# The band mask of the sliding-window group, moved from a VectorE add into a TensorE product

## The chip, the cores and the metric

The kernel runs on one core of a Trainium2 chip. The metric is the device time in microseconds (us) of one execution, as the median of several runs.

## What is computed

Two decoder layers on 512 tokens of width 1024. Each layer has an input projection, two attention groups side by side, an output projection and a squared-ReLU MLP. The change touches the second group alone, sliding-window attention with sinks (8 query heads, 2 key heads, blocks of 128 queries against 256 keys):

```python
s = jnp.einsum('bnqkgd,bnskd->bnkgqs', qb, kb).astype(jnp.float32) * scale
mask = (diff >= 0)[None] & (diff < WINDOW)[None] & (k_abs >= 0)
s = jnp.where(mask, s, NEG)
m = jnp.maximum(jnp.max(s, axis=-1, keepdims=True), sink)
p = jnp.where(mask, jnp.exp(s - m), 0.0)
probs = p / (jnp.sum(p, axis=-1, keepdims=True) + jnp.exp(sink - m))
o = jnp.einsum('bnkgqs,bnskd->bnqkgd', probs, vb.astype(jnp.float32))
```

The first group, stick-breaking attention, runs between the steps of the second one and shares all engines with it.

## The kernel before, in words

Every engine runs its own program. All of them walk one list of steps, `ORDER` (line 103), written out by hand; a step is a word of letters and a number (`WS4`), each engine does its part of the steps that concern it, in this order, and semaphores tie the engines together. An engine that waits holds up everything behind it in the list. The list runs once per layer in the attention part; after it come the rest of the output projection and the MLP.

All matrix products are done with operands split in a high and a low half (fp32r), so that one product of the mathematics is three on TensorE. ScalarE makes the high halves (`split`, line 503, for weights), GpSimd or VectorE the low ones.

The steps of the sliding-window group, with n from 0 to 7 (two pairs of head groups times four blocks; blocks 0 and 4 have 128 keys instead of 256):

- `WS` (PE, L387): scores of four heads into the PSUM tile `W`, twelve products with 64 rows of contraction (one half of the array each), 256 or 128 columns wide.
- `WK` (DVE, L893): adds the band mask `band` (0 or -1e30) to `W` and writes `probs` in SBUF. It then releases `W` (`w_drained`).
- `WM` (DVE, L901, L903, L905): maximum over the keys from `probs`, then two small operations on 4 columns.
- `WE` (ACT, L611, L613): four exponentials in place in `probs`, each with its sum, and one of the sinks.
- `WN` (DVE), `WT` (PE, L397, transposes into `W`), `WH` (ACT), `WL` (DVE), `WA` (PE, L411, probabilities times values), `WO` (ACT), `WD` (DVE), `MH` and `ML` (norm and split of the output).

`W` has one user at a time: `WS`, `WT`, the transposes of values `VT` (PE, L370; values of tiles 2, 8, 9, 14 and 17) and the norms take it in the order of the list, and each waits on `w_drained` until the one ahead has been read out. In the list `VT9` stands between `WS2` and `WE2`, and `VT14` between `WS4` and `WE4`.

Of the first group these steps are named below: `BS` (PE, L425 and L427: scores, with a mask that is put into PSUM by a product of the identity `ident_r` with `strict`), `BX` (PE, L437), `BA` (PE, L450), `BE` (ACT), `BO` (ACT, L600), `XE` and `XH` (ACT, L590, L595) and `XL` (POOL, L723). `T` and `U` (PE, L328 to L330) are the input projection, `TE` and `TL` (DVE, L833 and L852) its read-out and low halves; `CL` (POOL, L675) makes the low halves of weights.

Of the kernel before, what the change touches and what calls it, by code (L numbers as in the profile page):

```python
# [102 lines left out]
ORDER = """  # L103
T0 U0 NA0 NAD0 NAE0 NAF0 CH3 TE0 TH0 T1 U1 TE1 TL0 TH1 T2 CL3 TL1 CH4 BS0 U2 T3 U3 TE2 CL4 T4 CH5 BE0 CH6
BP0 VT2 BH0 BL0 BX0 CL5 VH2 TE3 VL2 XE0 CL6 U4 TE4 XH0 TH3 CH7 T5 CL7 U5 TL3 XL0 TH4 TL4 BS1 BE1 TE5 CH8 T6
TH5 BP1 BA0 U6 BH1 TL5 WS0 T7 TE6 BL1 WK0 TH6 BX1 TL6 CL8 WM0 U7 WE0 WN0 XE1 T8 TE7 CH9 TH7 XH1 CL9 BO0 WT0
WH0 TL7 BD0 WL0 CH10 BS2 WS1 U8 WK1 WM1 XL1 T9 CL10 BE2 WE1 TE8 VT8 BP2 CH11 WN1 VH8 VL8 BA1 BO1 BD1 U9 CH12
WT1 WA0 CL11 BH2 BL2 T10 WO0 WH1 WL1 BX2 XE2 XH2 WS2 WD0 WK2 WM2 U10 MH0 BS3 TE9 ML0 XL2 CH13 VT9 WE2 VH9
VL9 T11 CL12 BA2 BE3 BO2 WN2 TE10 BP3 CL13 CH14 U11 WT2 BD2 BH3 CL14 WA1 TH10 TE11 WO1 TL10 CH15 T12 WD1 U12
WH2 TH11 BL3 BX3 WL2 MH1 CL15 WS3 TE12 WK3 CH16 XE3 XH3 TL11 XL3 T13 ML1 WM3 U13 TE13 BA3 BS4 BO3 T14 WE3  # L110
U14 WN3 CH17 BE4 TH12 BD3 WT3 WA2 T15 BP4 WO2 TL12 U15 WH3 WD2 BH4 TH13 TE14 BL4 BX4 MH2 XE4 CL16 TL13 XH4
CL17 WL3 XL4 ML2 WS4 WK4 WA3 VT14 WM4 WE4 VH14 BS5 T16 WO3 TE15 WD3 BE5 U16 MH3 WN4 VL14 WT4 WH4 BP5 WL4 T17
TH15 BH5 TL15 ML3 WS5 BL5 CH18 WK5 CH19 TE16 WM5 TH16 U17 GH0 BA4 BO4 GL0 BD4 WE5 BX5 XE5 WA4 WO4 TL16 WN5
CL18 XH5 WT5 XL5 WD4 WH5 BS6 WL5 GH1 MH4 ML4 WS6 BA5 BE6 BO5 WK6 WM6 BP6 BD5 BH6 BL6 WA5 WE6 WO5 WN6 WD5
CH20 WT6 WH6 MH5 BX6 WL6 CL19 TE17 ML5 WS7 XE6 WA6 XH6 WK7 WM7 BS7 WO6 WD6 WE7 MH6 XL6 WN7 GL1 WT7 BE7 WH7
CH21 ML6 BP7 WL7 CL20 BH7 WA7 WO7 BL7 VT17 VH17 WD7 VL17 BX7 MH7 NW0 ML7 CL21 NWD0 NWE0 BA6 GH2 XE7 XH7 OS0
OS1 NWF0 OE0 OS2 XL7 BO6 BD6 CH22 OE1 BA7 OS3 OE2 BO7 OS4 OE3 BD7 OE4 OS5 NS0 GL2 CL22 CH23 CL23 OS6 OE5
NSD0 OS7 CH24 GH3 GL3 OE6 OE7 CL24 NSE0 NSF0
# [68 lines left out]
def build(nc, x_in, positions, weights, gains_in, sinks_in, inv_freq_in, out):  # L187
    with ExitStack() as ctx:
# [34 lines left out]
        minus_tri = sb("minus_tri", [P, P], F32R)  # L223
        minus_one = sb("minus_one", [P, P], F32R)
        strict = sb("strict", [P, P], F32R)
        band = sb("band", [P, 2 * P])
        gains = sb("gains", [P, GAINS * DEPTH + KC])
        sinks = sb("sinks", [P, DEPTH * SWA_HEADS])
        gain = sb("gain", [P, GAINS + KC])
# [90 lines left out]
        def _(pe):  # L320
# [25 lines left out]
            with pe.Fori(0, DEPTH) as l:  # L346
                for step, n in STEPS:
# [24 lines left out]
                    elif step == "WS":  # L372
# [6 lines left out]
                                TL_USE["TL", TILE_OF["swq", 2 * pair + 1]], TL_USE["TL", TILE_OF["swk", 0]]))  # L379
                        k0, at0 = (b - 1, 0) if b else (0, P)  # L380
                        for i in range(2):
                            for g in range(KV_HEADS):

                                half = slice(g * DH, (g + 1) * DH)
                                dst = W[:, g, i * 2 * P + at0:(i + 1) * 2 * P]
                                for f, (ql, kl) in enumerate(((0, 0), (0, 1), (1, 0))):
                                    mm = pe.matmul(dst, qsw[half, i, ql, b * P:(b + 1) * P],  # L387
                                                   ksw[half, kl, k0 * P:(b + 1) * P], start=f == 0, stop=f == 2)
                        mm.then_inc(w_full, 1)
                    elif step == "WT":  # L390

# [103 lines left out]
        def _(act):  # L495
# [51 lines left out]
            with act.Fori(0, DEPTH) as l:  # L547
                for step, n in STEPS:
# [25 lines left out]
                    elif step == "BE":  # L574

                        act.wait_ge(z_full, l * SB_HEADS + n + 1)
                        if n:
                            act.wait_ge(sb_alo, l * SB_HEADS + n)
                        act.activation(work[:, :], Z[:, 0:Z_ALL], ACT.Abs)
                        act.drain()  # L580
                        act.activation(work[:, :], work[:, :], ACT.Exp, scale=-1.0)
                        act.drain()
                        act.activation(work[:, :], work[:, :], ACT.Ln, bias=1.0).then_inc(sb_ln, 1)
                    elif step == "BH":
                        act.wait_ge(sb_sp, l * SB_HEADS + n + 1)
                        act.activation(sp[:, 0], work[:, :], ACT.Identity).then_inc(sb_hi, 1)
                    elif step == "XE":

                        act.wait_ge(zx_full, l * SB_HEADS + n + 1)
                        act.activation(work[:, :], Z[:, 0:Z_ALL], ACT.Exp).then_inc(z_drained, 1)  # L590
                    elif step == "XH":
                        act.drain()
                        if n:
                            act.wait_ge(o_full, l * O_USES + O_USE["BA", n - 1] + 1)
                        act.activation(at[:, 0], work[:, :], ACT.Identity).then_inc(sb_ahi, 1)  # L595
                    elif step == "BO":

                        act.wait_ge(o_full, l * O_USES + O_USE["BA", n] + 1)
                        a, b = n % 2 * DH, (1 - n % 2) * DH
                        act.activation(other[a:a + DH, :], O[b:b + DH, :], ACT.Identity).then_inc(o_moved, 1)  # L600
                    elif step == "GH":
                        act.wait_ge(sb_o, l * PAIRS + n + 1)
                        if n == 0:
                            act.wait_ge(tile_done, l * DENSE + IN_TILES + CREDIT)
                        act.activation(mix_sb[:, 0, n], o[:, n % 2], ACT.Identity,
                                       scale=gain[:, KC + n:KC + n + 1]).then_inc(mb_hi, 1)
                    elif step == "WE":
                        act.wait_ge(swa_max, l * SWA_STEPS + n + 1)
                        at0 = 0 if n % NB else P
                        for i in range(4):  # L610
                            act.activation(probs[:, i, at0:], probs[:, i, at0:], ACT.Exp, bias=small[:, 0, i:i + 1],  # L611
                                           accum_out=small[:, 3, i:i + 1])
                        act.activation(small[:, 2, :], small[:, 1, :], ACT.Exp).then_inc(swa_exp, 1)  # L613
                    elif step == "WH":
                        act.wait_ge(w_full, l * W_USES + W_USE["WT", n] + 1)
                        kb = 0 if n % NB else 1
                        if n:
                            act.wait_ge(o_full, l * O_USES + O_USE["WA", n - 1] + 1)
                        act.activation(pt[:, 0, kb:], W[:, kb:], ACT.Identity).then_inc(pt_hi, 1)
                    elif step == "WO":  # L620

# [48 lines left out]
        def _(pool):  # L670
# [14 lines left out]
            def constant(dst, value, fill, compare, base, step, channel):  # L685
# [59 lines left out]
        def _(dve):  # L745
# [64 lines left out]
            with dve.Fori(0, DEPTH) as l:  # L810
# [4 lines left out]
                for step, n in STEPS:  # L815
# [68 lines left out]
                    elif step == "GL":  # L884
# [178 lines left out]
```

## Time and profile before

| | |
|---|---|
| median of 3 runs | 1345.56 us (1344.0 to 1346.63) |
| span of the profiled execution (first to last instruction) | 1343.2 us; the page gives no other time for this execution |
| PE busy | 1220.6 us, 91% of the span |
| DVE, ACT, POOL busy | 722.7, 545.8 and 554.2 us |
| mean granted TensorE clock | 0.939 of 2.4 GHz |
| L893, the masked copy | 16 times, 17.4 us busy |
| L901, the maximum | 16 times, 17.4 us busy |

The attention part of layer 0 lies from about 40 to 300 us of the span, that of layer 1 from about 690 to 950 us; the MLPs behind them are the stretches in which PE is never idle. A granted clock of 1.0 is 2.4 GHz, of 0.5 it is 1.2 GHz; a value between tells how much of a stretch ran at either. Times of a row count from the start of the span.

### The profile page before, as it was taken

How to read it: one execution, taken by the hardware profiler on the slowest of the kernel's cores; microseconds unless marked ns; L12 is line 12 of the kernel's file. 1: busy time of each engine (PE TensorE's matmuls, PEld its weight loads, DVE VectorE, ACT ScalarE, POOL GpSimd, SP SyncE). 2: the span in 40 equal slices, each digit the busy share in tenths (PEclk: the TensorE clock that was granted, in tenths of full speed). 3: DMA queues.
4: the chain of work that ended last, by engine and by line, in shares of the span. 5: the costliest groups of instructions: out<-in, count | busy, mean ns of one | idle time of the engine just before them, and what ended most of it. 6: DMA issues, size and time to landing. Idle time of an engine off the chain costs nothing.

```text
span 1343.2 us, 16565 instructions
## 1 busy us (share of the span) xinstructions
PE 1220.6 (91%) x5498; PEld 996.3 (74%) x5498; DVE 722.7 (54%) x912; ACT 545.8 (41%) x793; POOL 554.2 (41%) x249
## 2 busy tenths in 40 slices
PE   2989896798999999999998999859899999999994
PEld 2767785677888888888867877647688888888883
DVE  7576868788532222222548578777854222222246
ACT  4445556524423313223443554763433242332332
POOL 5334312245454444444542232313455445444453
PEclk9988987698999999999999989969999999999997
DMA  3211201011232322222221110001033232223222
GB/s 134 79 37 47 74 16 32 32 63 54 90 113 90 109 94 94 95 93 95 93 81 47 48 64 32 32 17 63 32 98 116 86 106 98 94 96 103 85 91 94
DMA packets 29296, 101.25 MB, mean 75 GB/s; under 512 B 3632, under 2 KB 3632, under 8 KB 29232
## 3 DMA queue, kind: packets, MB, share of 16 engines
q1 hardware_dynamic: 27936, 98.33, 22.0%
q10 hardware_dynamic: 1296, 2.13, 0.4%
q8 instruction: 34, 0.56, 0.2%
q14 instruction: 30, 0.25, 0.1%
HBM read 98.34 MB, written 2.10 MB: 75 GB/s over the span
## 4 chain that ended last, share of the span: by engine, by line
issue 60%; POOL 33%; POOLq 4%; DVE 2%; DMA 0%; PE 0%; DVEq 0%; ACT 0%; SPq 0%; ACTq 0%
POOL w L675 31%; POOLq L683 3%; POOL stage L723 2%; DVE sin L787 1%; DVE xa L764 1%; POOLq L673 0%; DVE x L1007 0%; DMA inv_freq<-in_inv_freq 0%; PE W L492 0%; DVE acc L802 0%; POOLq L681 0%; POOLq L730 0%; DVEq L803 0%; DVE work L749 0%; DVE rms_a L758 0%
## 5 line engine op out<-in xcount | busy, mean ns | idle before, releaser
L675 POOL TENSOR_TENSOR w<-raw,w 128x1024 fp32r<-128x1024 f32 x183 | 458.0, 2505 | 555.5 <-ACT w L503 536.9
L503 ACT ACTIVATE w<-raw 128x1024 fp32r<-128x1024 f32 x180 | 188.7, 1050 | 221.3 <-PE D L330 211.6
L328 PE MATMUL D<-stage,w 128*128 128x512 f32 x576 | 226.2, 393 | 3.6 <-DVE kf L955 3.6
L330 PE MATMUL D<-stage,w 128*128 128x512 f32 x576 | 225.4, 391 | 0.0
L329 PE MATMUL D<-stage,w 128*128 128x512 f32 x576 | 225.2, 391 | 0.0
L328 PE MATMUL D<-xm,w 128*128 128x512 f32 x512 | 202.7, 396 | 8.5 <-POOL w L675 8.5
L329 PE MATMUL D<-xm,w 128*128 128x512 f32 x512 | 201.3, 393 | 0.0
L330 PE MATMUL D<-xm,w 128*128 128x512 f32 x512 | 201.1, 393 | 0.0
L328 PE MATMUL D<-xa,w 128*128 128x512 f32 x352 | 150.6, 428 | 29.0 <-DVE xa L764 22.1
L976 DVE TENSOR_TENSOR kf<-o 128x512 f32<-128x512 f32 x64 | 61.7, 963 | 194.0 <-ACT o L645 193.7
L990 DVE TENSOR_TENSOR other<-D,probs 128x512 f32<-128x512 f32 x64 | 44.3, 692 | 203.2 <-PE D L330 203.2
L329 PE MATMUL D<-xa,w 128*128 128x512 f32 x352 | 145.0, 412 | 0.0
L330 PE MATMUL D<-xa,w 128*128 128x512 f32 x352 | 144.0, 409 | 0.0
L328 PEld LDWEIGHTS D<-stage,w 128*128 128x128 f32 x576 | 108.8, 189 | 28.0 <-DVE kf L955 5.6
L330 PEld LDWEIGHTS D<-stage,w 128*128 128x128 f32 x576 | 108.9, 189 | 22.9
L329 PEld LDWEIGHTS D<-stage,w 128*128 128x128 f32 x576 | 109.0, 189 | 22.5
L328 PEld LDWEIGHTS D<-xm,w 128*128 128x128 f32 x512 | 97.4, 190 | 29.9 <-issue 9.8
L723 POOL TENSOR_TENSOR stage<-work,stage 128x1280 fp32r<-128x1280 f32 x16 | 48.9, 3055 | 164.6 <-ACT stage L595 164.6
L329 PEld LDWEIGHTS D<-xm,w 128*128 128x128 f32 x512 | 97.5, 190 | 20.9 <-issue 0.5
L330 PEld LDWEIGHTS D<-xm,w 128*128 128x128 f32 x512 | 97.5, 190 | 20.7
L328 PEld LDWEIGHTS D<-xa,w 128*128 128x128 f32 x352 | 71.0, 202 | 48.3 <-DVE xa L764 23.1
L645 ACT ACTIVATE o<-D 128x512 f32<-128x512 f32 x64 | 38.1, 596 | 141.1 <-PE D L330 141.0
(152 smaller groups left out, 1581.1 us busy)
## 6 DMA issues: line engine op xcount, KB each, us to landing
raw<-in_weights SPq DMA_DIRECT2D x183, 512.0 KB, 3.3
x<-in_x ACTq DMA_DIRECT2D x8, 256.0 KB, 8.5
out_x<-x SPq DMA_DIRECT2D x8, 256.0 KB, 2.1
other<-in_positions SPq DMA_DIRECT2D x1, 256.0 KB, 3.5
gains<-in_gains ACTq DMA_DIRECT2D x1, 28.0 KB, 4.7
inv_freq<-in_inv_freq SPq DMA_DIRECT2D x1, 0.5 KB, 4.5
sinks<-in_sinks SPq DMA_DIRECT2D x1, 8.0 KB, 7.0
```

The costliest lines, as they stand in the source:

```text
L328: pe.matmul(bank, w[:, slot, 0, k], rhs[:, 0, c], start=start, stop=False)
L329: pe.matmul(bank, w[:, slot, 0, k], rhs[:, 1, c], start=False, stop=False)
L330: mm = pe.matmul(bank, w[:, slot, 1, k], rhs[:, 0, c], start=False, stop=stop)
L503: act.activation(w[:, slot_of(at_layer), 0], raw[:, p % 2], ACT.Identity).then_inc(w_hi, 1)
L645: act.activation(relu[c % 2], D[:, (MLP_TILE + c) % 2], ACT.Relu).then_inc(mlp_relu, 1)
L675: pool.tensor_tensor(w[:, slot, 1], raw[:, p % 2], w[:, slot, 0].bitcast(F32), ALU.subtract).then_inc(w_ready, 1)
L683: pool.drain().then_inc(sq_added, 1)
L723: pool.tensor_tensor(at[:, 1], work[:, :], at[:, 0].bitcast(F32), ALU.subtract).then_inc(sb_alo, 1)
L764: dve.scalar_tensor_tensor(dst[:, 1, c], x[:, c], gain, dst[:, 0, c].bitcast(F32), ALU.mult, ALU.subtract).then_inc(ready, 1)
L787: dve.scalar_tensor_tensor(sin[:, :], kf[:, k], -part, sin[:, :], ALU.mult, ALU.add)
L976: dve.tensor_tensor(kf[:, c % 2], relu[c % 2], relu[c % 2], ALU.mult).then_inc(mlp_sq, 1)
L990: dve.tensor_tensor(other[:, :], D[:, tile % 2], rms2, ALU.mult).then_inc(d_drained, 1)
```

## The change

`WK` goes, from the list and from the program. Ahead of the score products of each of the two query parts, two products of the identity with `band` (128 rows of contraction, one per key head) start the sums in `W`; the score products follow in an order that alternates the two key heads. `WM` takes its maximum from `W`, `WE` reads `W`, and it is the fourth exponential of `WE` that now releases `W`. The mask is built in `work` and copied to `band` as fp32r.

```diff
-        band = sb("band", [P, 2 * P])
+        band = sb("band", [P, 2 * P], F32R)
...
                         for i in range(2):
+                            dst = [W[:, g, i * 2 * P + at0:(i + 1) * 2 * P] for g in range(KV_HEADS)]
                             for g in range(KV_HEADS):
-
-                                half = slice(g * DH, (g + 1) * DH)
-                                dst = W[:, g, i * 2 * P + at0:(i + 1) * 2 * P]
-                                for f, (ql, kl) in enumerate(((0, 0), (0, 1), (1, 0))):
-                                    mm = pe.matmul(dst, qsw[half, i, ql, b * P:(b + 1) * P],
-                                                   ksw[half, kl, k0 * P:(b + 1) * P], start=f == 0, stop=f == 2)
+                                pe.matmul(dst[g], ident_r[:, :], band[:, at0:], start=True, stop=False)
+                            for f, (ql, kl) in enumerate(((0, 0), (0, 1), (1, 0))):
+                                for g in range(KV_HEADS):
+
+                                    half = slice(g * DH, (g + 1) * DH)
+                                    mm = pe.matmul(dst[g], qsw[half, i, ql, b * P:(b + 1) * P],
+                                                   ksw[half, kl, k0 * P:(b + 1) * P], start=False, stop=f == 2)
...
                         for i in range(4):
-                            act.activation(probs[:, i, at0:], probs[:, i, at0:], ACT.Exp, bias=small[:, 0, i:i + 1],
-                                           accum_out=small[:, 3, i:i + 1])
+                            last = act.activation(probs[:, i, at0:], w_scores[:, i, at0:], ACT.Exp,
+                                                  bias=small[:, 0, i:i + 1], accum_out=small[:, 3, i:i + 1])
+                        last.then_inc(w_drained, 1)
...
-                    elif step == "WK":
-                        at0 = 0 if n % NB else P
-                        dve.wait_ge(w_full, l * W_USES + W_USE["WS", n] + 1)
-                        dve.tensor_tensor(probs[:, :, at0:], w_scores[:, :, at0:],
-                                          band[:, at0:].unsqueeze(1).to_broadcast([P, 4, 2 * P - at0]),
-                                          ALU.add).then_inc(w_drained, 1)
-                        dve.drain()
                     elif step == "WM":
...
-                        dve.tensor_reduce(small[:, 5, :], probs[:, :, at0:], AX.X, ALU.max)
+                        dve.wait_ge(w_full, l * W_USES + W_USE["WS", n] + 1)
+                        dve.tensor_reduce(small[:, 5, :], w_scores[:, :, at0:], AX.X, ALU.max)
```

On PE, the step `WS2` before (`L437` is the end of `BX2`, `L328` the projection behind it):

```order
L437 MATMUL Z<-stage,minus_tri 128x256 x2
L437 MATMUL Z<-stage,minus_one 128x128 x2
L375 REGISTER_ALU
L387 MATMUL W<-ksw,xm 128x256 [waits w_drained]
L387 MATMUL W<-ksw,xm 128x256 x11
L328 MATMUL D<-xa,w 128x512
```

and now (`L439` is the former `L437`, `L389` the former `L387`):

```order
L439 MATMUL Z<-stage,minus_tri 128x256 x2
L439 MATMUL Z<-stage,minus_one 128x128 x2
L375 REGISTER_ALU
L384 MATMUL W<-band,ident_r 128x256 [waits w_drained]
L384 MATMUL W<-band,ident_r 128x256
L389 MATMUL W<-ksw,xm 128x256 x6
L384 MATMUL W<-band,ident_r 128x256 x2
L389 MATMUL W<-ksw,xm 128x256 x6
L328 MATMUL D<-xa,w 128x512
```

Four products with 128 rows have come in, two of them between products with 64 rows.

On PE, the steps `WS4`, `WA3` (`L411`), `VT14` (`L368`, `L370`) and the head of `BS5` (`L425`) before:

```order
L378 REGISTER_ALU [waits w_drained]
L387 MATMUL W<-ksw,xm 128x128 [waits qk_ready]
L387 MATMUL W<-ksw,xm 128x128 x11
L403 REGISTER_ALU [waits pt_ready]
L411 MATMUL O<-pt,vsw 128x256 [waits o_drained]
L411 MATMUL O<-pt,vsw 128x256 x7
L367 REGISTER_ALU
L368 REGISTER_ALU [waits kf_full]
L370 MATMUL W<-ident_r,kf 128x128 [waits w_drained]
L370 MATMUL W<-ident_r,kf 128x128 x3
L425 MATMUL Z<-xm 128x512 [waits z_drained]
```

and now (`L413` is the former `L411`, `L427` the former `L425`):

```order
L384 MATMUL W<-band,ident_r 128x128 x2
L389 MATMUL W<-ksw,xm 128x128 x6
L405 REGISTER_ALU [waits pt_ready]
L413 MATMUL O<-pt,vsw 128x256 [waits o_drained]
L413 MATMUL O<-pt,vsw 128x256 x7
L367 REGISTER_ALU
L368 REGISTER_ALU [waits kf_full]
L370 MATMUL W<-ident_r,kf 128x128 [waits w_drained]
L370 MATMUL W<-ident_r,kf 128x128 x3
L427 MATMUL Z<-xm 128x512 [waits z_drained]
```

`VT14` stands where it stood, right behind `WA3` and ahead of `BS5`; what its `w_drained` waits for was the masked copy of `WS4` and is now the fourth exponential of `WE4`.

## Rows read from the trace of the kernel before

**Rows 1.** Busy time by stretch: us; PE, PEld, DVE, ACT, POOL busy (instructions); PE clock.

```profile
100.00:150.00 50.00, 48.49 (x237) 39.07 (x236) 35.53 (x47) 31.86 (x53) 20.00 (x8) 0.90 0.19 64
200.00:250.00 50.00, 35.05 (x189) 29.17 (x187) 40.59 (x60) 29.54 (x56) 14.03 (x5) 0.76 0.08 24
```

**Rows 2.** Timeline, PE, layer 0: start, length, line, operation, count [idle before, releaser].

```profile
124.58 0.98 PE L387 MATMUL W<-ksw,xm 64*128 64x256 f32 x12
...
129.59 0.79 PE L425 MATMUL Z<-xm 64*128 64x384 f32 x3
130.30 0.33 PE L427 MATMUL Z<-strict,ident_r 128*128 128x128 f32 x1
130.56 0.55 PE L425 MATMUL Z<-xm 64*128 64x128 f32 x3
...
133.42 0.65 PE L370 MATMUL W<-ident_r,kf 128*128 128x128 f32 x4 [1.24 <-DVEq L848]
```

**Rows 3.** Timeline, PE, a stretch at half clock.

```profile
166.72 1.33 PE L425 MATMUL Z<-xm 64*128 64x384 f32 x3
167.97 0.47 PE L427 MATMUL Z<-strict,ident_r 128*128 128x128 f32 x1
168.38 0.90 PE L425 MATMUL Z<-xm 64*128 64x128 f32 x3
```

**Rows 4.** Timeline, all engines, around WM2 and WE2 of layer 0.

```profile
126.94 1.22 DVE L901 TENSOR_REDUCE small<-probs 128x4 f32<-128x1024 f32 x1
...
127.36 2.94 POOL L723 TENSOR_TENSOR stage<-work,stage 128x1280 fp32r<-128x1280 f32 x1 [13.07 <-ACT stage L595]
...
128.23 2.09 DVE L903 SCALAR_TENSOR_TENSOR small<-small,neg_sink 128x4 f32<-128x4 f32 x1
...
130.22 4.72 POOL L675 TENSOR_TENSOR w<-raw,w 128x1024 fp32r<-128x1024 f32 x2
...
130.40 2.24 DVE L905 TENSOR_TENSOR small<-small,neg_sink 128x4 f32<-128x4 f32 x1
...
132.67 0.51 ACT L611 ACTIVATE probs<-probs,small 128x256 f32<-128x256 f32 x1 [3.86 <-DVE small L905]
...
134.56 0.19 ACT L611 ACTIVATION_READ_ACCUMULATOR probs<-probs,small 128x1 f32 x1
```

**Rows 5.** Timeline, all engines, around WS4, VT14 and WE4 of layer 0.

```profile
188.40 0.89 PE L387 MATMUL W<-ksw,xm 64*128 64x128 f32 x12
...
189.35 0.69 DVE L893 TENSOR_TENSOR probs<-W,band 128x512 f32<-128x512 f32 x1 [1.31 <-PE W L387]
...
190.29 0.60 PE L370 MATMUL W<-ident_r,kf 128*128 128x128 f32 x4
...
191.15 0.17 DVE L905 TENSOR_TENSOR small<-small,neg_sink 128x4 f32<-128x4 f32 x1
191.18 2.93 POOL L723 TENSOR_TENSOR stage<-work,stage 128x1280 fp32r<-128x1280 f32 x1 [19.65 <-ACT stage L595]
...
191.35 0.40 ACT L611 ACTIVATE probs<-probs,small 128x128 f32<-128x128 f32 x1 [0.24 <-DVE small L905]
...
192.81 0.19 ACT L611 ACTIVATION_READ_ACCUMULATOR probs<-probs,small 128x1 f32 x1
```

**Rows 6.** Timeline, all engines, between WS3 and BA3 of layer 0.

```profile
159.14 2.81 POOL L675 TENSOR_TENSOR w<-raw,w 128x1024 fp32r<-128x1024 f32 x1
...
159.92 1.23 DVE L893 TENSOR_TENSOR probs<-W,band 128x1024 f32<-128x1024 f32 x1 [0.19 <-issue]
161.31 1.19 DVE L852 TENSOR_TENSOR xm<-kf,xm 128x512 fp32r<-128x512 f32 x1 [0.16 <-issue]
...
163.31 0.50 PE L450 MATMUL O<-stage,xm 128*128 128x512 f32 x1 [3.20 <-DVEq L951]
```

**Rows 7.** Timeline, ACT, BO4 ahead of WE5.

```profile
208.48 0.60 ACT L600 ACTIVATE other<-O 64x512 f32<-64x512 f32 x1
```

**Rows 8.** Timeline, DVE, WM7 of layer 0.

```profile
246.08 2.22 DVE L905 TENSOR_TENSOR small<-small,neg_sink 128x4 f32<-128x4 f32 x1
```

More of the change, by code:

```diff
@@ L105 @@
 BP0 VT2 BH0 BL0 BX0 CL5 VH2 TE3 VL2 XE0 CL6 U4 TE4 XH0 TH3 CH7 T5 CL7 U5 TL3 XL0 TH4 TL4 BS1 BE1 TE5 CH8 T6
-TH5 BP1 BA0 U6 BH1 TL5 WS0 T7 TE6 BL1 WK0 TH6 BX1 TL6 CL8 WM0 U7 WE0 WN0 XE1 T8 TE7 CH9 TH7 XH1 CL9 BO0 WT0
-WH0 TL7 BD0 WL0 CH10 BS2 WS1 U8 WK1 WM1 XL1 T9 CL10 BE2 WE1 TE8 VT8 BP2 CH11 WN1 VH8 VL8 BA1 BO1 BD1 U9 CH12
-WT1 WA0 CL11 BH2 BL2 T10 WO0 WH1 WL1 BX2 XE2 XH2 WS2 WD0 WK2 WM2 U10 MH0 BS3 TE9 ML0 XL2 CH13 VT9 WE2 VH9
+TH5 BP1 BA0 U6 BH1 TL5 WS0 T7 TE6 BL1 TH6 BX1 TL6 CL8 WM0 U7 WE0 WN0 XE1 T8 TE7 CH9 TH7 XH1 CL9 BO0 WT0
+WH0 TL7 BD0 WL0 CH10 BS2 WS1 U8 WM1 XL1 T9 CL10 BE2 WE1 TE8 VT8 BP2 CH11 WN1 VH8 VL8 BA1 BO1 BD1 U9 CH12
+WT1 WA0 CL11 BH2 BL2 T10 WO0 WH1 WL1 BX2 XE2 XH2 WS2 WD0 WM2 U10 MH0 BS3 TE9 ML0 XL2 CH13 VT9 WE2 VH9
 VL9 T11 CL12 BA2 BE3 BO2 WN2 TE10 BP3 CL13 CH14 U11 WT2 BD2 BH3 CL14 WA1 TH10 TE11 WO1 TL10 CH15 T12 WD1 U12
-WH2 TH11 BL3 BX3 WL2 MH1 CL15 WS3 TE12 WK3 CH16 XE3 XH3 TL11 XL3 T13 ML1 WM3 U13 TE13 BA3 BS4 BO3 T14 WE3
+WH2 TH11 BL3 BX3 WL2 MH1 CL15 WS3 TE12 CH16 XE3 XH3 TL11 XL3 T13 ML1 WM3 U13 TE13 BA3 BS4 BO3 T14 WE3
 U14 WN3 CH17 BE4 TH12 BD3 WT3 WA2 T15 BP4 WO2 TL12 U15 WH3 WD2 BH4 TH13 TE14 BL4 BX4 MH2 XE4 CL16 TL13 XH4
[L112 to L115, printed above, removed]
+CL17 WL3 XL4 ML2 WS4 WA3 VT14 WM4 WE4 VH14 BS5 T16 WO3 TE15 WD3 BE5 U16 MH3 WN4 VL14 WT4 WH4 BP5 WL4 T17
+TH15 BH5 TL15 ML3 WS5 BL5 CH18 CH19 TE16 WM5 TH16 U17 GH0 BA4 BO4 GL0 BD4 WE5 BX5 XE5 WA4 WO4 TL16 WN5
+CL18 XH5 WT5 XL5 WD4 WH5 BS6 WL5 GH1 MH4 ML4 WS6 BA5 BE6 BO5 WM6 BP6 BD5 BH6 BL6 WA5 WE6 WO5 WN6 WD5
+CH20 WT6 WH6 MH5 BX6 WL6 CL19 TE17 ML5 WS7 XE6 WA6 XH6 WM7 BS7 WO6 WD6 WE7 MH6 XL6 WN7 GL1 WT7 BE7 WH7
 CH21 ML6 BP7 WL7 CL20 BH7 WA7 WO7 BL7 VT17 VH17 WD7 VL17 BX7 MH7 NW0 ML7 CL21 NWD0 NWE0 BA6 GH2 XE7 XH7 OS0
@@ L698, in _ @@
             pool.memset(row, -1.0)
-            constant(band[:, :], 0.0, NEG, ALU.is_ge, P, -1, 1)
-            pool.affine_select(out=band[:, :], in_=band[:, :], compare_op=ALU.is_gt, fill=NEG, base=0,
-                               pattern=[[1, 2 * P]], channel_multiplier=-1).then_inc(masks, 1)
+            window = work[:, 0:2 * P]
+            constant(window, 0.0, NEG, ALU.is_ge, P, -1, 1)
+            pool.affine_select(out=window, in_=window, compare_op=ALU.is_gt, fill=NEG, base=0,
+                               pattern=[[1, 2 * P]], channel_multiplier=-1)
             pool.drain()
-            for dst, src in ((ident_r, diag), (minus_tri, tri), (minus_one, row), (strict, low)):
+            for dst, src in ((ident_r, diag), (minus_tri, tri), (minus_one, row), (strict, low), (band, window)):
                 pool.tensor_copy(dst[:, :], src).then_inc(masks, 1)
```

## The prediction

> **What bounds the kernel now.** Read the busy time by stretch first. From 100 to 150 us TensorE works 48.5 of 50 us, so what it gets to do in addition lengthens the kernel; from 200 to 250 us it works 35 and VectorE 40.6 [rows 1]. So the masked copy can be worth something only in the second stretch, and there only where VectorE's work, not a transfer between engines, is what others wait for. The MLP isn't touched. Next read the timelines around the eight WS steps of a layer, to see which wait ends last behind each. I tell layer 0; layer 1 has the same gaps. Times are those of the profiled execution, whose span, 1343.2 us, is 2.4 us under the median of the runs; I add the change to the median, 1345.56 us.
>
> **What goes.** Sixteen masked copies: twelve of 1.23 us [rows 6], four of 0.69 us [rows 5], 17.5 us of VectorE in all.
>
> **What comes on TensorE.** Four products of 128 rows per WS, two of them inside the run of 64-row products. No such step is in the trace, but BS has the same pattern: a 128-row mask product between 64-row ones. Three 64-row products of 384 columns take 0.71 us until the mask product starts (129.59 to 130.30), where their columns at 2.4 GHz are 0.48; the mask product of 128 columns then takes 0.26 us until the next 64-row product, where its columns are 0.05 [rows 2]. One excursion from 64 to 128 rows and back thus costs 0.43 us beyond columns. The new WS makes one more such excursion (the first two products join 128-row work that was there) and streams 4 x 256 columns, 0.43 us: **0.86 us** per WS. Blocks 0 and 4 have half the columns, 0.64, but there WS itself shrinks by only 0.09 us (0.98 to 0.89) [rows 2, 5], so I take 0.7. At half clock the same sums are 1.25 less 0.96, plus 0.41 less 0.11, 0.59 us for the excursion, plus 0.85 for columns [rows 3]: 1.44. The bounds for a WS of 256 columns are thus 0.43 (columns at full clock, excursions hidden) and 1.44; I take 0.86, since most of the stretches run at full clock (0.90 and 0.76 on the mean [rows 1]).
>
> A page weighs in here. The Trainium skill ("TensorE: Matmul & The Clock Gate", section Back-to-back issue gap) gives a product N/2.4 + 2.5 ns at full clock, which makes four products of 256 columns 0.44 us, with no charge for changing the number of rows. The rows of BS speak against leaving that charge out; its time is a rival below.
>
> **What else changes hands.** The maximum from PSUM instead of SBUF: the copy read as many columns from PSUM in 1.23 us, the maximum takes 1.22 from SBUF [rows 4, 6], so nothing. The exponentials from PSUM: 0.51 us now [rows 4]; ACT's reads of PSUM and SBUF differ by too little to count. One longer cast at the start of POOL lies ahead of the first weights. The real change of hands is that **W is now released by the fourth exponential**, so VT9 and VT14, which stand ahead of any other use, wait for WM and WE.
>
> **Step by step, per layer.**
> - WS0 and WS1: TensorE goes on without a gap behind them, so their price is paid: 0.7 + 0.86.
> - WS2 with VT9. TensorE idles 1.24 us ahead of VT9 (133.42) already. VectorE's two small operations of WM2 take 2.09 and 2.24 us, because GpSimd's XL2 (127.36 to 130.30) and two weight splits behind it are running: the first ends with XL2 at 130.32, the second with the next split at 132.64 [rows 4]. WS2 now starts at 124.58, as before, and ends at 126.42 (125.56 + 0.86); the maximum ends at 127.7, after XL2 has started. XL2 hangs on BX2, not on WS2, so the small operations end at 132.64 as before: **the copy's 1.3 us are lost behind GpSimd**. WE2 starts at 132.67 as before, its fourth sum ends at 134.75 [rows 4], and VT9 follows at 134.8 instead of 133.42 [rows 2]: +1.4, WS2's own 0.86 included.
> - WS3: behind it TensorE idles 3.20 us until BA3, which waits for VectorE's ML1. VectorE runs the copy (159.92 to 161.15), then TL11, which takes 1.19 us and ends as the weight split of GpSimd (to 161.95) lets it [rows 6]. Without the copy TL11 starts earlier and ends at the same place. The 0.86 us of WS3 lies inside the gap. Together 0.
> - WS4 with VT14. WS4 ends at 189.29 + 0.7 = 189.99. Without the copy (0.79 us from its start to that of the maximum) the last small operation starts at 191.15 + 0.7 - 0.79 = 191.06, WE4 at 191.26 instead of 191.35, and its fourth sum ends at 192.9 (it was 193.00). VT14, at 190.29 before, starts at 193.0 [rows 5]: **+2.7**, and BS5 with the projection behind it stands in that queue on TensorE. That is TensorE's own work, so nothing there catches up.
> - WS5: BO4, which ACT runs ahead of WE5 and which waits for TensorE's BA4, ends at 209.08 [rows 7], 0.1 us after the last operation of WM5; so the copy's time is worth nothing and WS5 delays BA4: +0.86.
> - WS6: here VectorE is what others wait for. This stretch has a mean clock of 0.76 [rows 1]; at half clock 1.44 comes and 1.23 + 0.1 goes: +0.1.
> - WS7: WM7 is stalled as WM2 is, its last operation ending at 248.30 [rows 8]; TensorE has idle time behind BS7. 0.
>
> That is 0.7 + 0.86 + 1.4 + 0 + 2.7 + 0.86 + 0.1 + 0 = 6.6 us a layer, 13.2 for two. WS0, WS1 and WS5 run partly at half clock, 0.58 more each; at a share of about one third, six steps add 1.2. Sum **+14.4 us, 1360 us**.
>
> **Rivals.**
> 1. *WM4 loses its race with XL4.* The second small operation starts at 191.15, GpSimd's XL4 at 191.18 [rows 5]. If WS4 costs over 0.82 us instead of 0.7, XL4 is first, and the operation ends with it at 194.11 as those of WM2 do. WE4 and VT14 then come 3.0 us later, 6 in both layers: **1366 us**. For it speaks the margin of 0.12 us; against it, that half the columns cost less than 0.86.
> 2. *Columns only.* If the band products cost their columns and no excursion, 0.43 and 0.21 us, the steps are 0.2 + 0.43 + 1.4 + 0 + 2.5 + 0.43 - 0.4 + 0 = 4.6 us a layer (VT9 doesn't care, VT14 still waits for WE4), 9.2 in both: **1355 us**. Against it stands the 0.43 us beyond columns in BS [rows 2]. The section of the Trainium skill named above would have it come out this way.
> 3. *The maximum slips in ahead of GpSimd: faster.* If WM2's two small operations ran before XL2 starts at 127.36, WM2 would end 5 us earlier, VT9 would find W free and its 1.24 us of idle time would go; WM7 would lose two stalls of about 4.3 us, with WE7 behind it, and WS6 would give 1. The point is that WS costs at most 0.18 us: the maximum (1.22), both small operations and their gaps need 1.6 us between the end of WS2 and 127.36. With 0.1 + 0.18 - 1.06 + 0 + 2.5 + 0.18 - 1 - 4.3 = -3.4 a layer: **1339 us**. Against it: the columns alone are 0.43.
> 4. *Gain and loss cancel*: the prices of rival 2, and WM7 alone slips in ahead of GpSimd, 4.3 against 4.6 us a layer: 1346 us. Against it: the end of WS7 would have to come early, too.
>
> What I can't place is where the half-clock stretches fall once the idle places move: VT14's new gap lies directly ahead of BS5, whose twelve products use half the array. The part of BS with 384 columns takes 1.66 us at half clock and 0.97 at full [rows 2, 3], so a whole BS of four parts some 2.5 us more, by my estimate. I take 3 us either way for this.
>
> **Numbers.** My forecast 0.62, rival 1 0.18, rival 2 0.12, rival 3 0.05, rival 4 0.03. So slower by over 0.2% (2.7 us, about what a measurement of this kernel can tell from no change) has 0.92, within 0.2% 0.03, faster 0.05. The range reaches from rival 2 less the clock's 3 us, 1352, to rival 1 with the clock's 3 and a bit, 1370.
>
> **What would show it.** Right: VT14 idle for about 1.8 us ahead of it, released by ACT's exponential; VT9 with 1.7 to 1.8 us of idle time instead of 1.24, released by ACT too; WS at 1.8 us instead of 0.98; the small operations of WM2 and WM7 still at 2 us each; VectorE some 17 us less busy. Wrong: a WS that grew by under 0.5 us, small operations at 0.16 us in WM2, a VT14 that doesn't wait, or the place from WS3 to BA3 shorter than before by the copy's 1.3 us.

## The result, and the profile after

**Slower.** The changed kernel takes 1363.63 us (median of 4 runs, 1357.32 to 1368.63), the kernel before on the same chip 1344.78 us (4 runs, 1342.63 to 1346.63): a ratio of 1.0136, with a 95% interval of 1.0105 to 1.0166. The forecast was slower, 1360 us. The profiled execution took 1363.58 us, its span 1361.8 us; in its trace the last TensorE product starts 18.6 us later than in the trace before.

The page's busy times come first. TensorE was busy for 1220.6 us before and has 22.2 us and 64 products more; VectorE was at 722.7 us.

```profile
PE 1242.8 (91%) x5562; PEld 1010.6 (74%) x5562; DVE 710.3 (52%) x896; ACT 544.4 (40%) x793; POOL 553.5 (41%) x250
```

VectorE is 12.4 us less busy, not 17.5: the copies went, but several operations that run beside GpSimd's take longer than before, as the next views show. The groups of lines answer how the rest moved (out and in, count, busy time, mean ns, and idle time ahead with its releaser). Before:

```profile
L387 PE MATMUL W<-ksw,xm 64*128 64x256 f32 x144 | 14.0, 335 | 7.2 <-DVEq L922 7.2
L903 DVE SCALAR_TENSOR_TENSOR small<-small,neg_sink 128x4 f32<-128x4 f32 x16 | 10.3, 641 | 1.3
L370 PE MATMUL W<-ident_r,kf 128*128 128x128 f32 x40 | 7.5, 319 | 2.5 <-DVEq L848 2.5
```

In the changed kernel (the former `L387` is `L389`, the former `L903` is `L901`):

```profile
L389 PE MATMUL W<-ksw,xm 64*128 64x256 f32 x144 | 17.4, 355 | 0.0
L384 PE MATMUL W<-band,ident_r 128*128 128x256 f32 x48 | 12.9, 354 | 7.9 <-DVEq L920 7.9
L901 DVE SCALAR_TENSOR_TENSOR small<-small,neg_sink 128x4 f32<-128x4 f32 x16 | 11.9, 744 | 1.3
L370 PE MATMUL W<-ident_r,kf 128*128 128x128 f32 x40 | 8.5, 352 | 6.5 <-ACT probs L613 6.5
```

The last line is the new wait in one number: ahead of VT9 and VT14 of both layers TensorE idles 6.5 us together instead of 2.5 (VT9 alone), and what ends it is ACT's exponential (L613), which now releases W. The first small operation of WM (L901) takes 1.6 us more in all.

**WS2 and VT9**, layer 0, on TensorE; the rows before are [rows 2].

```profile
128.11 0.45 PE L384 MATMUL W<-band,ident_r 128*128 128x256 f32 x2
128.50 0.63 PE L389 MATMUL W<-ksw,xm 64*128 64x256 f32 x6
129.05 0.50 PE L384 MATMUL W<-band,ident_r 128*128 128x256 f32 x2
129.49 0.62 PE L389 MATMUL W<-ksw,xm 64*128 64x256 f32 x6
130.03 0.50 PE L328 MATMUL D<-xa,w 128*128 128x512 f32 x1
...
138.30 1.12 PE L370 MATMUL W<-ident_r,kf 128*128 128x128 f32 x4 [1.59 <-ACT probs L613]
```

From start to start the first pair of mask products takes 0.39 us, the second 0.44, and the two halves of the scores 0.55 and 0.54, together 1.92 us. From its first start to its last end WS2 is 1.99 us long instead of 0.98: 1.01 us more. VT9 waits 1.59 us instead of 1.24. What it waits for stands in the same stretch on the other engines (compare [rows 4]):

```profile
130.15 1.22 DVE L899 TENSOR_REDUCE small<-W 128x4 f32<-128x1024 f32 x1 [2.26 <-PE W L389]
...
130.98 2.95 POOL L727 TENSOR_TENSOR stage<-work,stage 128x1280 fp32r<-128x1280 f32 x1 [14.60 <-ACT stage L597]
...
131.45 2.50 DVE L901 SCALAR_TENSOR_TENSOR small<-small,neg_sink 128x4 f32<-128x4 f32 x1
133.87 4.70 POOL L678 TENSOR_TENSOR w<-raw,w 128x1024 fp32r<-128x1024 f32 x2
134.03 2.25 DVE L903 TENSOR_TENSOR small<-small,neg_sink 128x4 f32<-128x4 f32 x1
```

The first small operation of WM2 ends at 133.95, with GpSimd's XL2 (133.93); the second at 136.28, with the next weight split. They take 2.50 and 2.25 us instead of 2.09 and 2.24. Of the copy's 1.3 us the longer WS2 used up 1.01, and the 0.3 that were left were spent waiting for GpSimd.

**WS4, VT14 and BS5**, layer 0, all engines ([rows 5] before; TensorE runs 4.57 us later up to here):

```profile
192.88 0.39 PE L384 MATMUL W<-band,ident_r 128*128 128x128 f32 x2
...
195.41 0.16 DVE L901 SCALAR_TENSOR_TENSOR small<-small,neg_sink 128x4 f32<-128x4 f32 x1
195.66 0.16 DVE L903 TENSOR_TENSOR small<-small,neg_sink 128x4 f32<-128x4 f32 x1
195.75 2.90 POOL L727 TENSOR_TENSOR stage<-work,stage 128x1280 fp32r<-128x1280 f32 x1 [19.52 <-ACT stage L597]
...
195.85 0.37 ACT L613 ACTIVATE probs<-W,small 128x128 f32<-128x128 f32 x1 [0.18 <-DVE small L903]
...
197.15 0.21 ACT L613 ACTIVATION_READ_ACCUMULATOR probs<-W,small 128x1 f32 x1
...
197.41 0.66 PE L370 MATMUL W<-ident_r,kf 128*128 128x128 f32 x4 [1.68 <-ACT probs L613]
```

The second small operation starts 0.09 us ahead of XL4 and takes 0.16 us; the race is won, by less than the 0.12 us that were predicted. VT14 stood directly behind WA3 and now waits 1.68 us for WE4. Behind it the clock differs as well. The table of stretches has, after the bounds and the length, the busy time of each engine and then the clock granted to TensorE. The kernel before, over BS5 of layer 0 and WS0 with the projection behind it in layers 0 and 1:

```profile
190.80:194.50 3.70, 3.70 (x18) 2.61 (x18) 1.10 (x5) 3.29 (x13) 2.93 (x1) 1.00 0.00 0
...
85.80:91.20 5.40, 5.30 (x24) 4.46 (x25) 4.53 (x8) 1.51 (x3) 0.00 (x0) 0.65 0.02 7
736.90:742.20 5.30, 5.24 (x24) 4.25 (x25) 4.49 (x8) 1.42 (x3) 0.00 (x0) 0.68 0.00 0
```

The same places in the changed kernel, with BS5 of layer 1 as the second row:

```profile
198.00:203.50 5.50, 5.50 (x18) 4.01 (x18) 3.47 (x11) 1.37 (x4) 0.65 (x1) 0.60 0.00 0
...
856.00:862.40 6.40, 6.40 (x18) 4.43 (x18) 3.47 (x11) 1.36 (x3) 0.27 (x1) 0.50 0.00 0
...
86.30:93.90 7.60, 7.59 (x28) 6.17 (x29) 5.02 (x12) 2.90 (x11) 0.00 (x0) 0.54 0.00 0
743.70:751.90 8.20, 8.19 (x28) 6.56 (x29) 5.02 (x12) 2.90 (x11) 0.00 (x0) 0.50 0.00 0
```

BS5 had full clock; now it has 0.60 and 0.50 of it (half clock is 1.2 GHz), and lasts 5.45 and 6.28 us instead of 3.73. WS0 with the projection behind it had 0.65 and 0.68 and now has 0.54 and 0.50.

**WS3 and BA3**, layer 0 ([rows 6] before):

```profile
163.74 2.82 POOL L678 TENSOR_TENSOR w<-raw,w 128x1024 fp32r<-128x1024 f32 x1
...
164.52 2.59 DVE L856 TENSOR_TENSOR xm<-kf,xm 128x512 fp32r<-128x512 f32 x1 [0.19 <-issue]
...
167.93 2.24 PE L452 MATMUL O<-stage,xm 128*128 128x512 f32 x8 [2.31 <-DVEq L949]
```

TL11 (L856) takes 2.59 us instead of 1.19, and its end, 167.11, lies 4.61 us after that of before (162.50): the shift that TensorE had collected by then (4.59, at BX3). That the copy no longer stands ahead of it bought nothing.

**The sum.** How much later TensorE reaches the next step than its shift up to there explains, by the starts of TensorE's steps in the two traces, in us:

| step | predicted per layer | layer 0 | layer 1 |
|---|---|---|---|
| WS0 | 0.7 | 2.26 | 3.00 |
| WS1 | 0.86 | 0.95 | 0.92 |
| WS2 with VT9 | 1.4 | 0.95 | 0.87 |
| WS3 to BA3 | 0 | 0.03 | 0.02 |
| BS4, its clock | not placed | -0.04 | 2.90 |
| WS4 with VT14 | 2.7 | 2.61 | 2.97 |
| BS5 and the projection behind it, their clock | not placed | 2.97 | 3.68 |
| WS5 | 0.86 | 0.82 | 0.84 |
| WS6 | 0.1 | 0.05 | 0.04 |
| WS7 | 0 | -0.24 | -0.19 |

These are 10.4 and 15.1 us, each read from one execution. What lies outside them makes -6.8, of which 4.6 us come from fewer half-clock stretches ahead of the two MLPs. In layer 0 the stretch from 284.7 to 341.8 us had a granted clock of 0.91, the one that answers to it, 295.3 to 350.1, has 0.97 and is 2.3 us shorter. The 2.90 us of BS4 in layer 1 can't be put down to the change: in experiment 8, which has neither the mask products nor the later release of W, BS4 of layer 1 has half clock too (5.90 us), and TensorE is 2.9 us later behind it.

### The profile page after: what moved, and what is told of

The parts are those of the page before. It is cut to its first block, busy times and chain, and to the rows that moved or that the text cites. A ratio compares the mean times of both kernels' runs of the same rounds, so it can differ in the third digit from the quotient of the medians.

```text
span 1361.8 us, 16662 instructions
## 1 busy us (share of the span) xinstructions
PE 1242.8 (91%) x5562; PEld 1010.6 (74%) x5562; DVE 710.3 (52%) x896; ACT 544.4 (40%) x793; POOL 553.5 (41%) x250
## 4 chain that ended last, share of the span: by engine, by line
issue 61%; POOL 33%; POOLq 3%; DVE 2%; DMA 0%; PE 0%; DVEq 0%; ACT 0%; SPq 0%; ACTq 0%
POOL w L678 31%; POOLq L686 3%; POOL stage L727 2%; DVE xa L768 1%; DVE sin L791 1%; POOLq L676 0%; DVE x L1005 0%; DMA inv_freq<-in_inv_freq 0%; DVE kf L787 0%; PE W L494 0%; DVE acc L806 0%; POOLq L684 0%; POOLq L734 0%; DVEq L807 0%; DVE work L753 0%
## 5 line engine op out<-in xcount | busy, mean ns | idle before, releaser
L328 PE MATMUL D<-stage,w 128*128 128x512 f32 x576 | 224.8, 390 | 2.9 <-DVE kf L953 2.9
L328 PE MATMUL D<-xm,w 128*128 128x512 f32 x512 | 201.4, 393 | 8.5 <-POOL w L678 8.5
L328 PE MATMUL D<-xa,w 128*128 128x512 f32 x352 | 151.5, 430 | 30.2 <-DVE xa L768 23.1
L974 DVE TENSOR_TENSOR kf<-o 128x512 f32<-128x512 f32 x64 | 64.8, 1013 | 188.9 <-ACT o L648 188.7
L328 PEld LDWEIGHTS D<-stage,w 128*128 128x128 f32 x576 | 108.1, 188 | 27.3 <-DVE kf L953 4.9
L329 PEld LDWEIGHTS D<-stage,w 128*128 128x128 f32 x576 | 108.1, 188 | 22.2
L328 PEld LDWEIGHTS D<-xm,w 128*128 128x128 f32 x512 | 96.9, 189 | 30.7 <-issue 9.8
L328 PEld LDWEIGHTS D<-xa,w 128*128 128x128 f32 x352 | 71.8, 204 | 50.3 <-DVE xa L768 23.9
```

What stands on the lines that cost most here:

```text
L328: pe.matmul(bank, w[:, slot, 0, k], rhs[:, 0, c], start=start, stop=False)
L329: pe.matmul(bank, w[:, slot, 0, k], rhs[:, 1, c], start=False, stop=False)
L974: dve.tensor_tensor(kf[:, c % 2], relu[c % 2], relu[c % 2], ALU.mult).then_inc(mlp_sq, 1)
```

## The experiments

The kernel before was run beside each: 1346.59 us (median of 17) for the first four, 1345.28 us (35) for the others. As a ratio of 1.0136 the change costs 18.3 us; the costs below are worked out from the ratios in the same way.

**1. The products away.** The mask is then left out of the computation, and the score products go back to the order in which they stood before, one key head after the other; all else is as in the changed kernel. The diffs of experiments 1 to 5 are against the changed kernel.

```diff
-                                pe.matmul(dst[g], ident_r[:, :], band[:, at0:], start=True, stop=False)
...
-                                                   ksw[half, kl, k0 * P:(b + 1) * P], start=False, stop=f == 2)
+                                                   ksw[half, kl, k0 * P:(b + 1) * P], start=f == 0, stop=f == 2)
```

> The changed kernel without its four band products: the mask is left out of the computation, and only VectorE's and ScalarE's part of the change is left (maximum and exponentials from PSUM, W released by the fourth exponential, no masked copy). Theory A (TensorE pays for the products and their change of rows, VT9 and VT14 wait for the release, and the copy's time is lost behind GpSimd because WS got longer): WS is 0.9 to 1.0 us as before; the maximum of WM2 now ends before GpSimd's XL2 starts, so its two small operations take 0.16 us instead of 2 us, VT9 has no gap (before 1.24), the same in WM7; VT14 still waits, about 2 us of idle time ahead of it. Sum -4 us a layer against the kernel before: about 1337 us, 1332 to 1342. Rival B (reading PSUM by VectorE and ScalarE and the later release are what costs, the products are cheap): 1355 us or more. Rival C (the clock's half-speed stretches alone make the difference): anywhere near 1345 to 1365, with WM2 still stalled.

Measured: 1343.64 us (12 runs), ratio 0.9981 (0.9965 to 0.9997). A hair faster, and less than expected. Its timeline, layer 0, all engines:

```profile
127.36 0.16 DVE L899 SCALAR_TENSOR_TENSOR small<-small,neg_sink 128x4 f32<-128x4 f32 x1
...
127.60 0.16 DVE L901 TENSOR_TENSOR small<-small,neg_sink 128x4 f32<-128x4 f32 x1
...
127.81 2.95 POOL L725 TENSOR_TENSOR stage<-work,stage 128x1280 fp32r<-128x1280 f32 x1 [12.90 <-ACT stage L595]
...
132.46 0.62 PE L370 MATMUL W<-ident_r,kf 128*128 128x128 f32 x4
...
191.45 1.11 PE L370 MATMUL W<-ident_r,kf 128*128 128x128 f32 x4 [2.10 <-ACT probs L611]
192.49 1.65 PE L425 MATMUL Z<-xm 64*128 64x512 f32 x3
...
248.06 1.52 DVE L927 TENSOR_TENSOR other<-other 128x256 f32<-128x256 f32 x1
249.65 2.64 DVE L934 TENSOR_TENSOR acc<-acc,other 128x128 f32<-128x128 f32 x2
```

The mechanism of rival 3 is true: without the products the small operations slip in ahead of XL2 (0.16 us each), VT9 (132.46) has no gap, and TensorE is 3.0 us earlier by WT2 (4.1 in layer 1). Three things took it back. The stretch from BA3 over BS4 to WT3 took 1.5 us in layer 0 and 4.3 in layer 1, where BS4 has half clock (6.28 us instead of 3.73), as it has in experiment 8 without the change. VT14 still waits, 2.10 us, and BS5 behind it runs at half clock throughout (6.28 us long in both layers): from WS4 to WT4 TensorE loses 6.7 us a layer. And at WM7 TensorE won 1.3 us, not 4.3: its small operations take 0.16 us, but the operations of WD6 that come next on VectorE now wait for GpSimd in their place, L927 with 1.52 us and L934 with 2.64, where they took 0.42 and 0.66.

**2. The products and the copy.** The copy `WK` is back and releases W; the exponentials read its result (the mask is added twice). So the products are paid, and the new wait is not.

```diff
-                            last = act.activation(probs[:, i, at0:], w_scores[:, i, at0:], ACT.Exp,
+                            act.activation(probs[:, i, at0:], probs[:, i, at0:], ACT.Exp, bias=small[:, 0, i:i + 1],
...
-                        last.then_inc(w_drained, 1)
+                    elif step == "WK":
```

> The band products as in the changed kernel, but the copy by VectorE kept (it adds the mask a second time, which changes no result), maximum and exponentials from SBUF and W released by the copy as before: only TensorE's part of the change. Theory A: WS is 2.0 us where it was 0.98; paid at WS0, WS1, WS4, WS5 and WS6 (0.8 + 1.0 + 0.8 + 1.0 + 1.4), hidden at WS2, WS3 and WS7; no new wait at VT14; WM4 now loses its race with GpSimd's XL4 (a small operation of 2 to 3 us), which VT14 doesn't feel. About +5 us a layer: 1355 us, 1350 to 1361. Rival B: within 3 us of the kernel before, 1342 to 1348. Rival C: WS0 to WS2 paid, but the sum decided by where half-clock stretches fall.

Measured: 1359.70 us (6 runs), ratio 1.0102 (1.0075 to 1.0128): the products by themselves cost 13.7 us. VT14 has no gap and BS5 is 3.74 us long in both layers. Here WM4 loses the race, since the copy makes it 0.69 us later:

```profile
194.73 2.92 POOL L726 TENSOR_TENSOR stage<-work,stage 128x1280 fp32r<-128x1280 f32 x1 [19.66 <-ACT stage L597]
195.18 2.48 DVE L906 SCALAR_TENSOR_TENSOR small<-small,neg_sink 128x4 f32<-128x4 f32 x1
```

That is rival 1's stall of 2.5 us. Between WS6 and WT6 TensorE falls 1.7 us a layer further behind the kernel before; in experiment 3, which has the same products and no copy, it falls behind by 0.07 us. There the change did gain what it was given.

**3. VT14 behind BS5.** Only the order of the changed kernel is altered.

```diff
-WS4 WA3 VT14 WM4 WE4 VH14 BS5 T16 WO3 TE15
+WS4 WA3 WM4 WE4 BS5 VT14 T16 WO3 VH14 TE15
```

> The changed kernel with VT14 moved behind BS5 (VH14 behind WO3), so that TensorE has work while WE4 reads W. Theory A: the gap of 1.68 us ahead of VT14 goes, BS5 follows WA3 at once, and BS5 and BS13 run at full clock (3.7 instead of 5.45 and 6.28 us). -1.7 us a layer for the gap, and about 2 to 4 more a layer for the clock: 1355 us, 1350 to 1360. Rival B (the gap is a symptom; the wait turns up later, at VH14, VL14 or WT4): 1362 to 1365 us with a new gap ahead of WT4 or WS5. Rival C: the gap goes, and the clock falls elsewhere for as long: 1360 us.

Measured: 1353.04 us (6 runs), ratio 1.0051 (1.0031 to 1.0071). The wait is covered, and **11 of the 18 us are gone** (18.3 less 6.9). In the two traces 3.3 and 6.1 us of this lie between WS4 and WT4 of the layers: the waits of 1.68 us, and the clock of VT14, BS5 and the projection behind them.

**4. The four mask products together, ahead of the scores.** Two 128-row pairs become one run of four; in each PSUM bank only the first starts a sum.

```diff
+                        for i in range(2):
+                            for g in range(KV_HEADS):
+                                pe.matmul(dst[i][g], ident_r[:, :], band[:, at0:], start=i == 0, stop=False,
+                                          skip_group_check=True)
                         for i in range(2):
-                                pe.matmul(dst[g], ident_r[:, :], band[:, at0:], start=True, stop=False)
```

> The changed kernel with all four band products ahead of the twelve score products, so that a WS has one change of rows instead of two round trips. Theory A (a round trip between 64 and 128 rows costs 0.43 us beyond columns): WS falls from 1.99 to about 1.55 us at full clock; -0.43 at WS0, WS1, WS4, WS5 and half of that or nothing at the others: -2 us a layer, 1360 us, 1355 to 1363; WM2 and WM7 are still caught by GpSimd, VT14 still waits. Rival (the products themselves cost the time, whatever stands between them): WS stays at 1.9 to 2.0 us and the time at 1363.

Measured: 1356.79 us (6 runs), ratio 1.0081 (1.0063 to 1.0099). WS2 on TensorE:

```profile
125.96 0.69 PE L384 MATMUL W<-band,ident_r 128*128 128x256 f32 x4
126.58 0.98 PE L390 MATMUL W<-ksw,xm 64*128 64x256 f32 x12
```

WS is 1.60 us long instead of 1.99, and 1.43 instead of 1.71 in blocks 0 and 4. The columns are the same and one excursion from 64 to 128 rows and back is gone, so it costs **0.39 us** beyond columns at 256 columns, 0.28 at 128. VT14 still waits 1.67 and 1.68 us, and BS5 has a clock of 0.74 and 0.68.

**5. Both edits**, the order of experiment 3 and the products of experiment 4 in one kernel.

> The two edits of the runs before in one: band products first, VT14 behind BS5. Theory A (two costs that stand apart: the change of rows, and TensorE idle ahead of VT14 with what the clock does behind it): the second edit again takes 7 to 11 us from 1357, as it did from 1364; 1349 us, 1345 to 1353. Rival B (both edits save the same half-clock stretch behind VT14): only the excursions of WS come off, 1352 to 1354 us, no better than VT14 alone.

Measured: 1346.92 us (12 runs), ratio 1.0019 (1.0004 to 1.0034). By themselves the edits save 11.4 and 7.4 us, together 15.7 of 18.3. The sum of the two, 18.8, agrees with 15.7 within the intervals, so most of the two costs stand apart. They need not be wholly separate: experiment 4 also shortened BS5 by 0.75 and 1.37 us, and that is saved only once.

**6. Then the mask products ahead of a wait.** WS0 waited for the rotated queries before its first product; the mask products don't need them. The diff is against experiment 5.

```diff
-                            pe.wait_ge(qk_ready, l * QK_TILES + 1 + max(
...
+                        if b == 0:
+                            pe.wait_ge(qk_ready, l * QK_TILES + 1 + max(
```

> As e5, and in the first block of a pair the band products stand ahead of the wait for queries and keys, so that at WS0 they run in the 4 to 5 us in which TensorE waits anyway. Theory A (WS0 pays its products because they stand behind the wait): the score products of WS0 start as early as in the kernel before and end as early; -0.6 us a layer at full clock, up to -1.2 at half: 1347.5 us, 1344 to 1352. Rival (the clock falls in the wait, and what is moved into it costs what it did): no difference to e5.

Measured: 1345.47 us (12 runs), ratio 1.0000 (0.9984 to 1.0015): as fast as the kernel before. The medians of this and of experiment 5 are 1.5 us apart, which is within the intervals. WS0 on TensorE:

```profile
83.69 0.56 PE L380 MATMUL W<-band,ident_r 128*128 128x128 f32 x4
87.82 0.89 PE L389 MATMUL W<-ksw,xm 64*128 64x128 f32 x12 [3.57 <-DVE xm L857]
```

The mask products lie in the idle time, and the scores have the length that they had at full clock before, 0.89 us.

**7. VT9 behind the projection too.** As experiment 3, for the smaller wait; the order also puts U11 ahead of BA2. The diff is against experiment 6.

```diff
-CH13 VT9 WE2 VH9 VL9 T11 CL12 BA2 BE3 BO2 WN2 TE10 BP3 CL13 CH14 U11 WT2
+CH13 WE2 T11 VT9 VH9 VL9 CL12 U11 BA2 BE3 BO2 WN2 TE10 BP3 CL13 CH14 WT2
```

> As e6, and VT9 moved behind T11, BA2 behind U11. Theory A (VT9 waits for the fourth exponential of WE2, which GpSimd's XL2 and two splits delay): TensorE has no gap behind BS3, T11 follows at once, VT9 starts without a wait; -1.5 us a layer: 1344.5 us, 1340 to 1350. Rival (BA2's users are late instead: BD2, BL3 and BX3): the gap of 0.8 us ahead of BX3 grows by as much, same time as e6.

Measured: 1349.22 us (12 runs), ratio 1.0028 (1.0009 to 1.0047). No gain, and most likely a loss against experiment 6: ten of its twelve runs lie above 1347 us, nine of the twelve of experiment 6 below. The theory that it would gain fell: VT9's gap goes, but the next wait grows. TensorE ahead of BX3 in experiment 6:

```profile
153.11 0.73 PE L440 MATMUL Z<-stage,minus_tri 128*128 128x512 f32 x2 [0.81 <-DVE stage L873]
```

and in experiment 7:

```profile
153.58 0.73 PE L440 MATMUL Z<-stage,minus_tri 128*128 128x512 f32 x2 [1.21 <-DVE stage L873]
```

BX3 waits for VectorE. VectorE's part of VT9 (L863) starts at 139.71 instead of 137.23, and the operation that BX3 waits for (L873) ends at 153.52 instead of 153.05. From BX2 to BX3 TensorE falls 3.5 and 1.2 us behind the kernel before in the two layers, 1.8 and 0.8 in experiment 6. (The execution in the trace is the fastest of experiment 7, 1344.09 us: in it BS4 of layer 1 has full clock, in that of experiment 6 half.)

**8. Control: VT14 behind BS5 in the kernel before.**

```diff
-WS4 WK4 WA3 VT14 WM4 WE4 VH14 BS5 T16 WO3 TE15
+WS4 WK4 WA3 WM4 WE4 BS5 VT14 T16 WO3 VH14 TE15
```

> The kernel before, with masked copy, and VT14 moved behind BS5: a control for the move. Theory A (the move pays only because the changed kernel makes VT14 wait for WE4; before, VT14 waits for nothing): same time as the kernel before, within 0.2%, 1343 to 1349. Rival (the move is worth something by itself): 1340 us or less.

Measured: 1345.12 us (12 runs), ratio 0.9995 (0.9976 to 1.0014). The order by itself is worth nothing; in experiment 3 it undoes what the new release of W had done.

**What decides BS5's clock** can be read across the kernels, layer 0 and layer 1, in us:

| kernel | mask products | VT14's wait | length of BS5 | BS5 to WT4 |
|---|---|---|---|---|
| before | no | none | 3.73, 3.73 | 9.10, 9.10 |
| changed | yes | 1.68, 1.68 | 5.45, 6.28 | 12.07, 12.77 |
| 1 | no | 2.10, 2.10 | 6.28, 6.28 | 13.00, 13.02 |
| 2 | yes | none | 3.74, 3.74 | 10.70, 9.95 |
| 3 | yes | none | 3.79, 3.74 | 11.08, 9.52 |
| 4 | yes, together | 1.67, 1.68 | 4.70, 4.91 | 12.19, 12.11 |
| 5 | yes, together | none | 3.72, 3.74 | 9.50, 11.09 |
| 6 | yes, together | none | 3.74, 3.74 | 9.50, 9.50 |
| 7 | yes, together | none | 3.74, 3.74 | 9.50, 9.50 |
| 8 | no | none | 3.73, 3.73 | 9.51, 9.51 |

In every layer with the gap the clock falls in BS5, with the products and without them; in no layer without it. (The last column holds VT14 itself, some 0.4 us, in 3 and in 5 to 8.) Without the gap a half-clock stretch can still come behind BS5, in the projection: in layer 0 of 2 and 3 and in layer 1 of 5. It costs 1.6 us there (10.70 against 9.10, 11.08 and 11.09 against 9.51), not 3 to 4. The 0.85 us in layer 1 of 2 have another cause: ahead of WT4 TensorE waits 0.69 us for VectorE, which WM4's lost race has delayed. That the gap goes with the clock of BS5 is shown; what in the chip's rule does it is not.

## Why the prediction was right

- **VT14**, the largest term: 2.7 predicted, 2.61 and 2.97 measured. Taking off the 4.57 us of shift, the last small operation starts at 191.09 (191.06 predicted) and VT14 at 192.84 (193.0). Experiments 3 and 8 show that it is the release of W: with VT14 out of the way, 11 us are gone, and the kernel before doesn't care.
- **VT9 with WS2**: 1.4 predicted, 0.95 and 0.87 measured. The stalls were as said (2.50 and 2.25 us, ending with GpSimd's operations), the gap 1.59 us where 1.7 to 1.8 had been named. VT9 itself starts 1.26 us later in both layers; 0.3 to 0.4 of it were won back by BA2, in a projection (T11) that ran partly at half clock in both traces (0.61 and 0.51 before, 0.73 and 0.56 now). The Trainium skill ("SBUF — State Buffer", section Who interferes with whom) says that a VectorE instruction with two SBUF inputs contends with a GpSimd one that reads SBUF, and that whoever issues first has the ports. The trace agrees, in both orders: 2.50 us behind XL2, 0.16 us when 0.09 us ahead of XL4.
- **WS3, WS6 and WS7**: 0, 0.1 and 0 predicted, 0.03, 0.05 and -0.24 measured in layer 0. In WS6 two errors cancel: at half clock the step became 1.73 us longer, not 1.44, and 1.68 us were won back behind it, not 1.33.
- **The excursion**: taken as 0.43 us from BS, measured as 0.39 by experiment 4. The WS term as a whole was too small, 1.01 us instead of 0.86 (0.82 instead of 0.7 in block 4). What was sized too small is the first pair: joining 128-row work, it was to cost its columns, 0.21 us, and it takes 0.39. Rival 2, columns only, falls with that; the formula of the Trainium skill ("TensorE: Matmul & The Clock Gate", section Back-to-back issue gap), given there for a single product by itself, makes four products 0.44 us as an estimate, and even in one run they take 0.62 (125.96 to 126.58).
- **Rival 1** missed by 0.09 us in both layers; experiment 2, with the copy's 0.69 us back, shows its stall.
- **Rival 3** had its mechanism right and its size wrong (experiment 1): the 4.3 us of WM7 were worth 1.3, since the stalls moved to the next VectorE operations, and VT14's cost was put at 2.5 us, without the clock behind it.
- **Rival 4** needed WM7 to slip in ahead of GpSimd. In the changed kernel it doesn't: its small operations (layer 0, 254.31 and 256.87) take 2.48 and 2.22 us.
- **The clock** was mis-sized. The prediction put WS0 at 0.7 plus a share; at half clock in both layers it cost 2.26 and 3.00. That clock isn't fixed by the products alone: with the same products WS0 of layer 1 is 2.97 us long in the changed kernel, 2.24 and 2.02 in experiments 2 and 3. And "I can't place" was not needed for BS5: the prediction saw the gap ahead of it and estimated some 2.5 us for a whole BS at half clock, but as a chance of either sign. It came in both layers, 2.97 and 3.68 with the projection. BS4 of layer 1 brought 2.90; why is open, and experiment 8 has it without the change. Other stretches gave back about 7 us.
- **The total.** The sum of 14.4 us was 18.6 in the trace. That it came so close is partly luck: BS4, BS5 and what WS0 cost above 0.7 brought some 13 us, of which the sum held 1.2, and 7 came back in places that it didn't name. The steps without the clock (WS1 to WS7 without BS4 and BS5) were 5.2 and 5.5 us a layer where 5.9 had been predicted; of these only WS6 came right by two errors.

## What to carry to other kernels

When a buffer's last reader changes, look up which step is next in line for the buffer and where it stands in its engine's order: here a wait of 1.7 us a layer cost 11 us of 18 with the clock behind it, and moving one step cured it. A mask added by TensorE is priced by its changes of row count and by the clock as much as by its columns (0.82 us at 128 columns, 1.01 at 256); put such products together, and ahead of a wait that they don't need. Time freed on an engine that waits for another one is worth nothing until it reaches the point before the other one starts: of the 1.3 us freed at WM2 the products left 0.3, which bought nothing; all 1.3 (experiment 1) got ahead of GpSimd and brought 3 to 4 by the next steps.

## What the runs showed of the hardware

- A gap of 1.7 to 2.1 us ahead of 64-row products went with a fall of the clock in them (BS5) in all six layers that had it, and in none of the fourteen without it. Elsewhere a gap doesn't settle it. In layer 1, where BA3 lies between the gap and BS4, BS4 kept full clock (3.73 us) behind a gap of 3.21 us in the kernel before and had mostly half behind the same gap in experiment 8 (5.90 us, 0.54); behind 2.70 us it had full clock in experiments 4, 5 and 7 (3.73) and not in 6 (6.14).
- The price of mask products hardly follows their columns: in experiment 4, four of 256 columns take 0.62 us in one run (125.96 to 126.58), four of 128 take 0.54 (191.49 to 192.03).
- Exponentials that read PSUM (changed kernel) are a little shorter than from SBUF (kernel before): 367 ns instead of 390 at 128 columns, 471 instead of 496 at 256; the reads of the sums behind them are longer, 202 ns instead of 187.
